# Moving the MLP gate's conditioning units of a streaming encoder layer into the MLP's own weight stream

## The chip, the cores and the metric

The kernel runs on the 8 cores of one Trainium2 chip. Every core holds 256 of the 2048 prompt positions (with a halo of 128 before them) and the 16 new frames of one of eight running streams, and reads all weights itself. The metric is the device time of the slowest core in microseconds; the median of the runs is what counts.

## The reference

One layer with two sub-layers, both modulated by a conditioning vector `c`:

```python
mod = jax.nn.silu(c) @ w_ada + b_ada                       # 1024 -> 6 x 1024
sh1, sc1, gt1, sh2, sc2, gt2 = jnp.split(mod, 6, axis=-1)
h = modulate(rms_norm(x, g_pre_mix), sh1, sc1)
# token mixing: one input projection, banded attention, conformer convolution, merge
x = x + gt1[:, None, :] * rms_norm(merged @ w_out, g_post_mix)
h2 = modulate(rms_norm(x, g_pre_ffn), sh2, sc2)
g_conv, new_ffn = causal_dwconv(h2 @ w_gate, ffn_hist, ffn_conv_w, ffn_conv_b)     # width 3
f = (jax.nn.gelu(g_conv, approximate=True) * (h2 @ w_up)) @ w_down                 # d_ff 2816
x = x + gt2[:, None, :] * rms_norm(f, g_post_ffn)
```

`D_MODEL` is 1024 and everything is float32. The change is about `gt2`, the gate of the MLP, which is needed only once `f` exists.

## The kernel before

**Weights as units.** Activations lie with features on the partitions, so a product is made a block of 128 output features (a tile) at a time. All weights are cut into 160 units of 1024x128 (eight blocks of 128x128); `STREAM` is their order and `UNIT[name]` the place of one in it. A conditioning unit is `("ada", part, k)`: part 0 to 5 in the order of the split above, k the output block; part 5 is the MLP's gate. In the MLP `("gate", i)` and `("up", i)` alternate for i = 0 to 21, and `("down", n)` follow. Before, the stream's end is: ... out 7 (unit 85), ada 5,0 to 5,7 (units 86 to 93), gate 0, up 0, gate 1, ... up 21 (94 to 137), down 0 to 21.

**The way of a unit.** SyncE's queue loads two units at a time (1 MB) into one of `RAW_PAIRS = 4` raw buffers (L518); pair n waits until both units of pair n-4 have been split. A float32 weight is used as two 16-bit parts: ScalarE makes the high part, float16 (`high_parts`, L869), then GpSimd (L559) or VectorE (L1114, `vector_lows`) the low part, bfloat16, raw minus high. `low_by_vector` says which: of `ada` 5 the odd k, of `up` the odd i but 1. Between out 5 and gate 0 (`whole_by_vector`) VectorE makes the high part too (L1111). There are 16 slots for split units. ScalarE and VectorE do the splits in between their other work, in program order and a number of units ahead: in the MLP `high_parts(UNIT["gate", i] + MLP_LEAD)` ahead of the tile's conv input and `high_parts(UNIT["up", i] + MLP_LEAD)` behind its gelu, with `MLP_LEAD = 12`; `vector_lows(UNIT["gate", i] + LEAD - 1)` ahead of VectorE's reading of gate i, with `LEAD = 10`.

**Products.** Activations are held as two float16 parts too, so a tile of 1024 input features is 24 matmuls (L577). A conditioning unit is 16 matmuls with four columns (L603, `ada_product`). The parts 2 to 4 are streamed between the other units ahead of the MLP; each is multiplied right behind the tile ahead of it (`late_products`) into four spare columns of that tile's PSUM bank, and whoever reads the tile (`made`) copies them to `ada_late`.

**Between out and the MLP.** For each of eight out tiles ScalarE writes the squares and the scaled tile (L1037 to L1039) and VectorE adds the squares (L1477); behind the one of the seventh tile it makes the coefficients of parts 4 and 3 (L1151 to L1172). In the code before, TensorE then does the eight products of part 5 into a bank of their own, of which the first waits for these coefficients (L599), with the row sums of the post norm (`token_sums`, L619) behind the second and the spreading of its result (`spread`, L630) behind the fifth. Root and reciprocal are made by ScalarE (L875) and VectorE (L1187 to L1192). Then comes the loop over eight feature blocks k, here called the x1 stage: VectorE scales by the norm and adds the residual (L1514, L1518), ScalarE writes the high part of `h2` and the squares and does a split, VectorE writes the low part of `h2` (L1507) and adds squares. TensorE multiplies the first five MLP units block by block as `h2` comes.

**The MLP loop.** The steps for each tile i, on VectorE and ScalarE in turn: VectorE scales the gate tile (L1554 to L1556) and writes the low part of the preceding product (L1545); ScalarE writes the conv's input (L1069 to L1071); VectorE convolves (L1563, L1565) and scales the up tile (L1574, L1575); ScalarE applies gelu (L1079); VectorE multiplies the two (L1586, "the product"); ScalarE writes its high part (L1082). At i = 0 VectorE makes the coefficients of part 5 ahead of the product. TensorE may be up to three tiles (six banks) ahead. In the down stage, tile 0 takes each product as it comes.

## Time and profile before

| | us |
|---|---|
| median of 3 runs (lowest, highest) | 490.96 (488.67, 491.11) |
| the profiled execution: its time | 489.17 |
| its slowest core, core 6: span | 487.4 |
| spans of the eight cores | 473.8 to 487.4 |
| TensorE busy | 406.3 (83%) |
| VectorE busy | 346.4 (71%) |
| ScalarE busy | 267.0 (55%) |
| GpSimd busy | 248.7 (51%) |

All rows are of core 6. Times in them count from the start of its span. PE is TensorE's matmuls, PEld its weight loads, DVE VectorE, ACT ScalarE, POOL GpSimd. The out tiles are made from 218 to 246 us, the x1 stage runs from 260 to 286, the MLP loop from 291 to 413, the down stage to 475.

### The profile page before, as it was taken

The numbers are of one execution on the slowest core, as the hardware profiler recorded it, in microseconds if no ns is written. First come the engines' busy times: TensorE is split into PE (matmuls) and PEld (weight loads), VectorE is DVE, ScalarE is ACT, GpSimd is POOL, SyncE is SP. The second block draws the span as 40 slices with busy tenths as digits, with TensorE's granted clock in tenths as the row PEclk, the third lists the DMA queues.
The fourth block names the chain that finished last, engine by engine and source line by source line (L and its number), as shares of the span: only waits on it lengthen the run. The fifth ranks groups of instructions, "written<-read, shape, count | busy, mean of one in ns | idle before, by whom it ended". The sixth has DMA issues, their size and how long they took to land.

```text
span 487.4 us, 9560 instructions; the slowest of 8 cores (473.8 to 487.4 us)
## 1 busy us (share of the span) xinstructions
PE 406.3 (83%) x3773; PEld 323.3 (66%) x3773; DVE 346.4 (71%) x743; ACT 267.0 (55%) x561; POOL 248.7 (51%) x119
## 2 busy tenths in 40 slices
PE   5346398899979969969934769999999997999993
PEld 5234276477757857757834557888888886888773
DVE  2799957867898995884987968867787887222305
ACT  3656539657655644934535635776777677432010
POOL 1356747998672891463457533566566533331001
PEclk9999789999998997997975989999999999998885
DMA  7986783778650881754666106556445654045002
GB/s 226 338 244 237 235 280 99 276 232 274 225 180 21 270 286 50 225 208 173 249 198 258 75 1 210 225 210 221 173 175 173 231 201 174 1 174 121 1 1 91
DMA packets 15197, 88.23 MB, mean 181 GB/s; under 512 B 3216, under 2 KB 4496, under 8 KB 4912
## 3 DMA queue, kind: packets, MB, share of 16 engines
q1 hardware_dynamic: 15008, 87.47, 52.5%
q8 instruction: 30, 0.49, 0.4%
q14 instruction: 15, 0.12, 0.1%
q10 hardware_dynamic: 144, 0.14, 0.1%
HBM read 86.14 MB, written 1.54 MB: 180 GB/s over the span
## 4 chain that ended last, share of the span: by engine, by line
PE 47%; DVE 32%; ACT 9%; issue 6%; DMA 4%; SPq 0%; DVEq 0%; ACTq 0%
PE banks L577 41%; DVE w_lo L1114 7%; DVE banks L1308 4%; ACT w_hi L869 3%; DMA xres<-in_x 3%; DVE banks L1565 3%; DVE h_words L1272 2%; DVE h_words L1507 2%; PE banks L603 2%; DVE banks L1563 2%; DMA raw<-in_w 1%; ACT conv_words L1069 1%; DVE banks L1586 1%; PE banks L704 1%; PE banks L630 1%
## 5 line engine op out<-in xcount | busy, mean ns | idle before, releaser
L559 POOL TENSOR_TENSOR w_lo<-raw,w_hi 128x1024 bf16<-128x1024 f32 x108 | 245.5, 2292 | 197.4 <-ACT w_hi L869 197.3
L577 PE MATMUL banks<-h_words,w_hi 128*128 128x276 f16 (+3 forms) x1184 | 226.8, 294 | 23.3 <-DVE h_words L1272 10.1
L869 ACT ACTIVATE w_hi<-raw 128x1024 f16<-128x1024 f32 x153 | 156.0, 1051 | 43.4 <-DMA raw<-in_w 43.3
L577 PE MATMUL banks<-h_words,w_lo 128*128 128x276 f16 (+3 forms) x592 | 173.7, 293 | 0.0
L577 PEld LDWEIGHTS banks<-h_words,w_hi 128*128 128x128 f16 x1184 | 116.8, 101 | 59.0 <-DVE h_words L1272 11.1
L1114 DVE TENSOR_TENSOR w_lo<-raw,w_hi 128x1024 bf16<-128x1024 f32 x52 | 80.6, 1563 | 8.0 <-ACT w_hi L869 7.7
L577 PEld LDWEIGHTS banks<-h_words,w_lo 128*128 128x128 bf16 x592 | 59.6, 101 | 16.2
L577 PE MATMUL banks<-shared,w_hi 128*128 128x272 f16 x352 | 67.8, 297 | 2.8 <-DVE shared L1545 2.8
L1308 DVE SCALAR_TENSOR_TENSOR banks<-glu,cst,banks 128x304 f32<-128x304 f32 x116 | 53.3, 532 | 0.0
L577 PE MATMUL banks<-shared,w_lo 128*128 128x272 f16 x176 | 52.3, 297 | 0.0
L577 PEld LDWEIGHTS banks<-shared,w_hi 128*128 128x128 f16 x352 | 36.4, 104 | 11.8 <-DVE shared L1545 3.1
L603 PE MATMUL banks<-cond,w_hi 128*128 128x4 f16 x384 | 24.0, 166 | 11.9 <-DVE mod L1156 8.3
L603 PEld LDWEIGHTS banks<-cond,w_hi 128*128 128x128 f16 x384 | 23.0, 100 | 13.5 <-issue 8.8
L577 PE MATMUL banks<-merged_words,w_hi 128*128 128x274 f16 x128 | 25.5, 301 | 4.7 <-DVE merged_words L1453 4.7
L1477 DVE TENSOR_TENSOR banks<-banks,gated 128x274 f32<-128x274 f32 (+1 forms) x15 | 6.6, 442 | 29.9 <-ACT gated L1092 29.9
L1563 DVE TENSOR_SCALAR banks<-conv_words,cst 128x274 f32<-128x274 f32 x22 | 12.4, 566 | 20.0 <-ACT conv_words L1071 20.0
L1079 ACT ACTIVATE conv_words<-banks 128x274 f32<-128x274 f32 x22 | 8.8, 399 | 31.3 <-DVE banks L1565 31.3
L603 PE MATMUL banks<-cond,w_lo 128*128 128x4 f16 x384 | 23.7, 165 | 0.0
L1565 DVE SCALAR_TENSOR_TENSOR banks<-conv_words,cst,banks 128x274 f32<-128x274 f32 x44 | 22.3, 507 | 1.6
L577 PE MATMUL banks<-att,w_hi 128*128 128x274 f16 x128 | 22.9, 280 | 0.5 <-DVE att L1437 0.4
L603 PEld LDWEIGHTS banks<-cond,w_lo 128*128 128x128 bf16 x384 | 21.6, 99 | 0.7
L577 PEld LDWEIGHTS banks<-shared,w_lo 128*128 128x128 bf16 x176 | 18.2, 104 | 4.4
(175 smaller groups left out, 488.1 us busy)
## 6 DMA issues: line engine op xcount, KB each, us to landing
raw<-in_w SPq DMA_DIRECT2D x80, 1024.0 KB, 6.2
xres<-in_x SPq DMA_DIRECT2D x2, 800.0 KB, 12.2
out_y<-xres SPq DMA_DIRECT2D x3, 272.0 KB, 2.2
cst<-in_consts SPq DMA_DIRECT2D x1, 485.0 KB, 4.9
out_y<-xres ACTq DMA_DIRECT2D x1, 136.0 KB, 2.0
out_y<-xres SPq DMA_DIRECT2D x1, 136.0 KB, 2.2
bias_s<-merged_words SPq DMA_DIRECT2D x8, 5.0 KB, 5.7
out_kp<-kk SPq DMA_DIRECT2D x1, 64.0 KB, 6.6
```

The source lines that it names most:

```text
L559: nc.gpsimd.tensor_tensor(w_lo[:, SLOT[u]], raw_unit(u), w_hi[:, SLOT[u]], ALU.subtract)\
L577: ins = pe.matmul(out, a[:, SLOT[u], wk, :], moving[:, xpart, k0 + n, cols], start=start and n == part == 0, stop=stop and n == len(tiles) ...
L603: ins = pe.matmul(out, a[:, SLOT[u], kt, :], cond4[:, kt, :], start=kt == 0 and a is w_hi, stop=kt == KD - 1 and a is w_lo)
L869: act.activation(w_hi[:, SLOT[u]], raw_unit(u), ACT.Copy).then_inc(hi_done, 1)
L1079: act.activation(gelu, gconv, ACT.Gelu_apprx_tanh).then_inc(gelu_ready, 1)
L1114: dve.tensor_tensor(w_lo[:, SLOT[u]], raw_unit(u), w_hi[:, SLOT[u]], ALU.subtract).then_inc(lo_vector, 1)
L1272: dve.scalar_tensor_tensor(out=h[:, 1, k, 0:S0], in0=hx[:, k, 0:S0], scalar=mod[:, 0, k, 0:1], in1=h[:, 0, k, 0:S0], op0=ALU.add, op1=ALU. ...
L1308: ins = dve.scalar_tensor_tensor(out=acc_c if j < TAPS - 1 else dw[:, c, :], in0=src, scalar=tap, in1=acc_c, op0=ALU.mult, op1=ALU.add)
L1477: ins = dve.tensor_tensor(acc[:, 0:n] if k == KD - 1 else total, sq[:, 0, 0:n] if k == 1 else total, sq[:, k, 0:n], ALU.add)
L1507: ins = dve.scalar_tensor_tensor(out=h2[:, 1, k, c], in0=xres[:, k, src], scalar=mod[:, 4, k, stream:stream + 1], in1=h2[:, 0, k, c], op0= ...
L1563: own.link(dve.tensor_scalar(gconv, src, tap, fconv_b[:, i:i + 1], ALU.mult, ALU.add))
L1565: ins = dve.scalar_tensor_tensor(out=gconv, in0=src, scalar=tap, in1=gconv, op0=ALU.mult, op1=ALU.add)
```

## The change

The eight units of part 5 leave their place ahead of gate 0. `("ada", 5, j)` now stands behind up 5, 7, 9, ... 19 (j = 0 to 7). All eight lows become GpSimd's. Each is multiplied behind its up tile, into the spare columns of that tile's bank, and copied by VectorE when it reads the tile. The coefficients of part 5 are made behind the MLP loop. `token_sums` and `spread` of the post norm stand directly behind the last out tile. Units from gate 0 on move: gate 0 is unit 86, up 3 is 93, up 5 is 97, ada 5,0 is 98, gate 6 is 99. `LEAD` and `MLP_LEAD` keep their values, which count units. Ahead of the x1 stage ScalarE no longer splits up to up 2, and in it the splits go to `UNIT["up", 3] + k` in place of `UNIT["up", 2] + k`.

```diff
+GATE_ADA = 4
...
-    order += [("ada", 5, k) for k in range(KD)]
     for i in range(FT):
         order += [("gate", i), ("up", i)]
+        if GATE_ADA <= i < GATE_ADA + 2 * KD and (i - GATE_ADA) % 2 == 1:
+            order += [("ada", 5, (i - GATE_ADA) // 2)]
...
+        if part == 5:
+            return False
...
-        if name[0] in ("in", "out"):
+        if name[0] in ("in", "out", "gate", "up"):
             tile = TILE[name]
...
-        elif name[0] == "ada" and 2 <= name[1] < 5:
+        elif name[0] == "ada" and name[1] >= 2:
             placed[u] = tile
...
-                if part == 5 and k == 0:
-                    pe.wait_ge(mod_ready, EARLY + 2)
...
-                while STREAM[u][0] == "ada" and STREAM[u][1] != 5:
+                while STREAM[u][0] == "ada":
                     ada_product(u)
...
-            for k in range(KD):
-                if k == 2:
-                    token_sums("post")
-                elif k == 5:
-                    spread("post")
-                ada_product(UNIT["ada", 5, k])
-
+            token_sums("post")
+            spread("post")
...
                         whole_tile(TILE[kind, i], UNIT[kind, i], h2, slice(0, HB)).then_inc(mm, 1)
+                        late_products(UNIT[kind, i])
...
-            high_parts(UNIT["up", 2])
             for k in range(KD):
...
-                high_parts(UNIT["up", 2] + k)
+                high_parts(UNIT["up", 3] + k)
...
-                vector_lows(UNIT["out", m] + LEAD - 1 if m < KD - 1 else UNIT["ada", 5, KD - 1])
+                vector_lows(UNIT["out", m] + LEAD - 1)
...
-                if i == 0:
-
-                    coefficients((5,), 0, KD, gate_coefs)
-                else:
+                if i > 0:
...
             product_low(FT - 1)
+            coefficients((5,), 0, KD, gate_coefs)
```

## Rows read from the trace of the kernel before

**Rows 1.** Busy time by stretches: PE, PEld, DVE, ACT, POOL, clock, DMA, GB/s.

```profile
267.00:291.00 24.00, 17.07 (x122) 13.07 (x121) 18.91 (x41) 13.60 (x30) 10.77 (x5) 0.87 0.12 44
...
351.00:363.00 12.00, 12.00 (x104) 9.94 (x102) 9.57 (x27) 7.60 (x19) 7.84 (x4) 1.00 0.53 197
```

**Rows 2.** Waits in the MLP, 303 to 411 us: total, times, longest.

```profile
DVE banks L1563 <- ACT conv_words L1071: 18.4, 20, 1.4
```

**Rows 3.** Timeline of VectorE, the conv's first instruction: start, duration, [idle <- releaser].

```profile
355.95 0.57 DVE L1563 TENSOR_SCALAR banks<-conv_words,cst 128x274 f32<-128x274 f32 x1 [0.61 <-ACT conv_words L1071]
...
361.24 0.57 DVE L1563 TENSOR_SCALAR banks<-conv_words,cst 128x274 f32<-128x274 f32 x1 [1.38 <-ACT conv_words L1071]
...
366.69 0.56 DVE L1563 TENSOR_SCALAR banks<-conv_words,cst 128x274 f32<-128x274 f32 x1 [0.61 <-ACT conv_words L1071]
```

**Rows 4.** The chain that ended last, one full unit on TensorE.

```profile
231.12 2.83 PE banks L577 x24
```

**Rows 5.** Timeline of TensorE: first and last of 32 conditioning matmuls; down stage.

```profile
230.17 0.17 PE L603 MATMUL banks<-cond,w_hi 128*128 128x4 f16 x1
...
230.95 0.17 PE L603 MATMUL banks<-cond,w_lo 128*128 128x4 f16 x1
...
413.79 0.64 PE L577 MATMUL banks<-shared,w_hi 128*128 128x272 f16 x2 [2.80 <-DVE shared L1545]
```

**Rows 6.** Timeline of VectorE at the end of the out stage.

```profile
249.92 3.02 DVE L1114 TENSOR_TENSOR w_lo<-raw,w_hi 128x1024 bf16<-128x1024 f32 x1
...
253.22 0.24 DVE L1151 TENSOR_TENSOR ada_sum<-ada_late,cst 128x16 f32<-128x16 f32 x2
...
254.15 0.44 DVE L1477 TENSOR_TENSOR acc<-banks,gated 128x274 f32<-128x274 f32 x1
```

**Rows 7.** Timeline of GpSimd, three places.

```profile
257.82 8.56 POOL L559 TENSOR_TENSOR w_lo<-raw,w_hi 128x1024 bf16<-128x1024 f32 x4 [5.96 <-ACT w_hi L869]
...
297.41 2.31 POOL L559 TENSOR_TENSOR w_lo<-raw,w_hi 128x1024 bf16<-128x1024 f32 x1 [9.59 <-ACT w_hi L869]
...
353.61 4.92 POOL L559 TENSOR_TENSOR w_lo<-raw,w_hi 128x1024 bf16<-128x1024 f32 x2 [1.81 <-ACT w_hi L869]
```

**Rows 8.** Timeline of ScalarE, two splits of the out stage.

```profile
238.99 1.06 ACT L869 ACTIVATE w_hi<-raw 128x1024 f16<-128x1024 f32 x1 [3.56 <-DMA raw<-in_w]
...
245.82 1.06 ACT L869 ACTIVATE w_hi<-raw 128x1024 f16<-128x1024 f32 x1 [1.15 <-DMA raw<-in_w]
```

**Rows 9.** Timeline of VectorE in the x1 stage: start, held instructions, end.

```profile
259.90 0.45 DVE L1514 TENSOR_TENSOR banks<-work,banks 128x274 f32<-128x274 f32 x1 [1.86 <-PE banks L630]
...
260.74 1.33 DVE L1522 TENSOR_TENSOR h_words<-mod,h_words 128x16 f16<-128x16 f32 x1
...
262.35 4.07 DVE L1507 SCALAR_TENSOR_TENSOR h_words<-xres,mod,h_words 128x258 f16<-128x258 f32 x2
...
285.49 0.45 DVE L1477 TENSOR_TENSOR acc<-banks,gated 128x274 f32<-128x274 f32 x1
```

**Rows 10.** Timeline of VectorE: MLP tile 0, one later tile, the last product.

```profile
296.48 0.17 DVE L1151 TENSOR_TENSOR ada_sum<-banks,cst 128x16 f32<-128x16 f32 x1
...
297.26 2.50 DVE L1586 SCALAR_TENSOR_TENSOR banks<-conv_words,up_shift 128x256 f32<-128x256 f32 x2
...
352.67 0.64 DVE L1586 SCALAR_TENSOR_TENSOR banks<-conv_words,up_shift 128x256 f32<-128x256 f32 x2
353.22 1.22 DVE L1114 TENSOR_TENSOR w_lo<-raw,w_hi 128x1024 bf16<-128x1024 f32 x1
...
412.12 0.64 DVE L1586 SCALAR_TENSOR_TENSOR banks<-conv_words,up_shift 128x256 f32<-128x256 f32 x2
```

**Rows 11.** Timeline of ScalarE, the same later tile.

```profile
353.43 0.39 ACT L1082 ACTIVATE shared<-banks 128x272 f16<-128x272 f32 x1
353.70 1.06 ACT L869 ACTIVATE w_hi<-raw 128x1024 f16<-128x1024 f32 x1
...
355.02 0.51 ACT L1069 ACTIVATE conv_words<-conv_words,gate_shift 128x256 f32<-128x256 f32 x1 [0.17 <-DVE gate_shift L1556]
```

More of the change, by code:

```diff
@@ L232 @@
          "end": (4, FC, FC // 4)}
-ADA_COL = {0: 0, 1: 32, 2: 64, 4: 96, 3: 128, 5: 160}
+ADA_COL = {0: 0, 1: 32}
 TOKEN_COL = 504
@@ L347, in streaming_layer @@
         ada_sum = sb("ada_sum", [P, 3, KD, 2])
-        ada_late = sb("ada_late", [P, 3, KD, 4])
+        ada_late = sb("ada_late", [P, 4, KD, 4])
         mod = sb("mod", [P, 6, KD, 2])
@@ L489, in ada_columns @@
         def ada_columns(part, k0, k1):
-            if 2 <= part < 5:
+            if part >= 2:
                 return ada_late[:, part - 2, k0:k1, :].rearrange("p k n -> p (k n)")
             at = ADA_COL[part]
-            return psum[:, ADA_EARLY if part < 2 else ADA_LATE, at + 4 * k0:at + 4 * k1]
+            return psum[:, ADA_EARLY, at + 4 * k0:at + 4 * k1]
         def raw_unit(u):
@@ L633, in spread @@
                 if kind == "end":
-                    pe.wait_ge(mod_ready, EARLY + 3)
                     for c in range(4):
@@ L1523, in _ @@
                 if k > 1:
-                    if k == 2:
-                        dve.wait_ge(ada_mm, sum(name[0] == "ada" for name in STREAM))
                     add_squares("ffn", k - 2, x1_sq)
```

## Prediction

> **What bounds the kernel now.** I read the busy time by stretches first [rows 1]. In the MLP (351 to 363 us) TensorE is busy all the time at the full granted clock, which looks like its bound. VectorE is busy 9.57 of 12 us. In the stage that makes the MLP's input (267 to 291 us) TensorE has gaps, VectorE is busy 18.9 of 24 us and the DMA hardly runs. Then I read what ended the waits in the MLP [rows 2]: VectorE waits 20 times for ScalarE's last conv input, some 0.9 us each. So VectorE and ScalarE hand each MLP tile to and fro, and this loop has a length of its own. From conv to conv it is 5.29 us behind an odd tile (355.95 to 361.24) and 5.45 behind an even one (361.24 to 366.69), 10.74 for two [rows 3]. TensorE needs 2.83 us for the 24 matmuls of a unit [rows 4], 5.65 for gate and up of one tile, 11.3 for two. It began ahead and would end early: when it has done what it can of the first down tile it waits 2.80 us for the last product of VectorE [rows 5]. Both are thus near the bound, and the loop decides the end. The down stage behind it is TensorE's alone.
>
> **What is removed ahead of the MLP.** The eight units' 128 small matmuls start about 25 ns apart (32 from 230.17 to 230.95) [rows 5], 0.4 us a unit. They lie in stretches in which TensorE is idle anyway, so their leaving gives nothing. What can gain is the path that sets the post norm: VectorE's sum of squares, which ends at 254.6 us.
>
> VectorE does casts and lows for 86 to 93 back to back from 231 to 253 us; 3.02 us for one low, against 1.23 alone, shows it held up while GpSimd runs a low [rows 6, 7]. Of them 87, 89 and 91 leave it. Unit 93 is then the fourth up unit, whose low is still VectorE's, and it needs ScalarE's split. ScalarE's times are set by transfers: it waits for raw data at 238.99 and takes the last pair at 245.82 us [rows 8]. I keep these, since the transfers are paced by the lows of the units 82 to 85, which do not move. ScalarE's squares of the last two out tiles stay at 246.8 and 247.6. GpSimd, though, now has all of 86 to 92, then 94 and 95, at 2.13 us: 91 ends at 244.4, 92 at 246.5. VectorE's low of 93 is then 246.5 to 247.75, its squares end at 248.2, and then come five small coefficient instructions, of which most have two SBUF inputs. (Held instructions in this trace are of that kind; the conv, with one such input, takes 0.57 us beside a running low at 355.95 [rows 3, 7].) GpSimd is in 94 from 247.8 to 249.9 and in 95 to 252.05. If two of the small ones are caught, once by each low, the sum starts at 252.85 instead of 254.15: gain 1.3 us. If none is caught the sum can start at 248.8: gain 5.3 us. I take 1.3, since the held instructions in this trace are held to the end of the low that runs [rows 9].
>
> **The x1 stage** (from 259.90 to the sum at 285.49 start, 285.94 end) [rows 9]. Of it about 10.5 us are VectorE held by GpSimd: 4.07 instead of 0.63 us for the low words of one tile of h2 (two instructions, 0.63 the pair at its shortest), 1.33 instead of 0.2 for the shift, and three more pairs at 2.0 to 3.9. GpSimd does four lows in a row from 257.82, and five more in the stage [rows 7]. The change removes ScalarE's four splits ahead of the stage and starts the others behind the fourth tile (gate 5, then up 5 of VectorE, the first conditioning unit, gate 6, up 6). That leaves three holds (two of 1.4 to 1.9 and one of 0.5 us). An unheld tile takes 1.8 us; eight tiles with these holds and the three last squares end 19.7 us after the start, against 26.0. Gain 6.3 us, with the first part 7.6. If the remaining lows held it as now, the gain would be about 3; if none held, 10.
>
> **First MLP tile.** VectorE's low of 1.23 us ahead of it [rows 10] goes to the second tile, which is counted in that tile's step below; the coefficients (0.78 us, 296.48 to 297.26) go behind the loop, where VectorE is idle; and the hold of 1.86 us on the product (2.50 for 0.64) goes, since GpSimd's low of 297.41 is no longer there. Together 3.8 us. The second tile's step then starts 11.4 us earlier: at 288.35, against 299.76.
>
> **What is added to the MLP.** TensorE: 8 x 0.4 = 3.3 us. From the last input tile of the first five units (290.8 now, 283.2 then) it has 1.8 + 39 x 2.83 + 3.3 us, and 7.8 for the 66 matmuls of the first down tile: about 406.5 us, so it is not the last. VectorE: eight copies of 128x4, 0.13 us each, 1 us. ScalarE: eight splits more. Its lookahead counts units, so at tiles 6, 8, ... 20 the call ahead of the gate does two splits instead of one, and that call is on the loop. I write T for the end of the preceding tile's product. From [rows 3, 10, 11] (T = 353.31): ScalarE's output copy at T+0.12, split at T+0.39, the next can start 0.95 later. With one split and VectorE's low ahead, conv input at T+1.71, conv at T+2.64, product at T+4.81, end T+5.45. Without the low: conv at T+2.28, end T+5.09. With two splits the conv input starts at T+2.39, conv at T+3.32, the product at T+5.49, end T+6.13 if nothing holds it.
>
> But by the stream's order, at tiles 6 to 16 GpSimd has three lows in a row there: the gate unit split at the end of the tile before, and both units of the double call. Now two take 4.92 us from T+0.30 [rows 7], as VectorE's own low goes first, and end at T+5.22. So the third runs from T+5.22 to T+7.35 and catches the product at T+5.49. A held 256-column instruction ends some 0.4 us behind the low: T+7.77, 1.64 us more. It does not help if the product starts first: at 297.26 the product began 0.15 us ahead of the low and its small second half was still held 2.1 us, the pair 2.50 us [rows 10]. The Trainium skill (SBUF — State Buffer, Reading the diagram) says that the port pair of VectorE and GpSimd is an exclusive lock, taken by whoever starts first for a whole instruction, and that a vector instruction with two SBUF inputs is concerned. By it the order of the two starts decides which half of the product waits, and a low that starts 0.3 us later would hold the small half for some 1.9 us. The holds in this trace agree.
>
> The steps of tiles 1 to 21: 5.45, 5.09, 5.2, 5.65, 5.22 (26.6); then five pairs of 7.77 + 5.22 (65.0); tile 16 7.77, 17 5.22, 18 6.13 (its units are GpSimd's and VectorE's, no hold), 19 5.58, tile 20 8.76 (two lows on VectorE with one of GpSimd between them, then a hold), 21 5.45. In all 130.5 us, against 113.0 now (299.76 to 412.76). The transfers have slack: the closest pair is issued behind VectorE's low at an even tile and is wanted 8.7 us later, against 6.2 us to land.
>
> **Sum.** -7.6 (to the sum of the ffn norm) -3.8 (first tile) +17.5 (the 21 steps) = +6.1 us; the last product at 418.8 instead of 412.76. The down stage has the same work. TensorE waits longer ahead of it, but its first matmuls there are already at the 1.2 GHz level now, so no price is added. The profiled execution has a span of 487.4 us and a time of 489.2; that gives 495.3. The median of the three is 1.8 us above this execution, so I forecast 497.0 us.
>
> **Rivals.**
> *The third low holds nothing* (faster). If GpSimd's third low slips past the product, or its lows find room earlier, six holds of 1.64 us and some 2.1 of tile 20 vanish: 17.5 becomes 5.6, the sum -5.8 us, 485 us. TensorE, ready at 406.5, would allow it. For it speaks that the product is asked for only 0.27 us behind the start of the third low; against, the row at 297.26. It decides where the six holds are shorter than 0.6 us each: then the time is that of before. Chance 0.22.
> *The early sum is not held* (near the same). The post norm gains 5.3 instead of 1.3, so +2.1 us and 493 us. For it: the held coefficient row now is 0.12 us and nothing shows these at a running low. Chance 0.17.
> *The gain of the x1 stage is smaller.* The remaining lows hold it as now (gain 3), or the MLP's data come late: +9.5 us, 500.5 us. Chance 0.12.
> *Nothing net*: holds in the MLP about half of mine: 491. Chance 0.07.
> *The forecast*: 0.42, its own range 494 to 500.
>
> The Trainium skill (TensorE: Matmul & The Clock Gate, Part 1) says that the array's clock falls to half after idling. The rows agree: 0.87 of full in 267 to 291, with gaps [rows 1]. With longer waits ahead of the down stage that would add 2 us at most, and the MLP, now at 1.00, has gaps for TensorE only near its end.
>
> **Chances.** Half a per cent, 2.5 us, is about what a measurement of this kernel tells from no change. Slower: 0.42 + 0.12 + half of 0.17 = 0.62. Same: the rest of 0.17 and 0.07, less a little to the faster side, 0.15. Faster 0.23. The range from 484.5 to 502 leaves out less than 2 in 10: the loop without holds is just inside, as is the smaller gain ahead.
>
> **What would show it.** The sum of squares of the post norm 1 to 5 us earlier; the x1 stage 20 us long in place of 26, with no four lows in a row; the first product 0.64 us long; in the MLP at even tiles from 6 on two splits ahead of the conv input, three lows of GpSimd in a row and a product of about 2.3 us; two tiles take 13.0 us in place of 10.74; TensorE with idle time near the MLP's end. It is wrong if the product at even tiles stays at 0.64 us, if the x1 stage keeps its 26 us, or if transfers become what ScalarE waits for in the MLP.

## The result, and the profile after

The changed kernel takes 496.88 us (median of 4 runs, 496.48 to 498.52) against 490.14 for the kernel before beside it (488.67 to 491.11): a ratio of 1.0137, 95% interval 1.0099 to 1.0175. It is slower by 6.7 us; 497.0 was forecast. In some executions cores show a lower granted clock than the others and the time is some per cent longer; ratios with an interval are taken from the fast ones alone, medians from all. The profiled execution took 498.52 us, its slowest core, core 5, has a span of 496.7, and the spans of the eight go from 483.8 to 496.7.

The first part of the profile's page of after, core 5 (busy time, share of the span, instructions):

```profile
PE 422.3 (85%) x3773; PEld 331.5 (67%) x3773; DVE 340.0 (68%) x743; ACT 270.4 (54%) x565; POOL 259.6 (52%) x123
```

VectorE is busy for 6 us less than before and the kernel is slower: the sum of busy time isn't what moved. Where it moved is read between anchors that both programs have, on each of the eight cores. The anchors are instructions on VectorE: the first addition of squares in the out stage, the last one, the first x1 instruction, the last addition of the FFN norm, the end of the product of tile 0, the end of the product of tile 21. Medians of the eight cores, in us:

| stretch | before | after | difference | forecast |
|---|---|---|---|---|
| post norm's squares, to their last addition | 21.2 | 20.1 | -1.1 | -1.3 |
| from there to the first x1 instruction | 5.3 | 4.9 | -0.4 | 0 |
| x1 stage | 26.04 | 20.4 | -5.6 | -6.3 |
| to the end of product 0 | 13.2 | 10.8 | -2.5 | -3.8 |
| 21 steps of the MLP loop | 113.05 | 129.1 | +16.0 | +17.5 |
| from product 21 to the end | 68.9 | 70.3 | +1.4 | 0 |
| all | 247.7 | 255.4 | +7.6 | +6.1 |

The terms add up to +7.8, since the median of sums isn't the sum of medians. The x1 stage and the loop agree to 0.15 us over the eight cores of each kernel. Of the others the first spreads by up to 3.9 us, the one to product 0 by 1.4, and the one to the end by 6.6 in before (68.1 to 74.6).

**The loop.** Timeline of VectorE, after, core 5, products and convs of tiles 10 to 12:

```profile
342.35 2.26 DVE L1575 SCALAR_TENSOR_TENSOR banks<-conv_words,up_shift 128x256 f32<-128x256 f32 x2
...
346.89 0.57 DVE L1555 TENSOR_SCALAR banks<-conv_words,cst 128x274 f32<-128x274 f32 x1 [1.38 <-ACT conv_words L1066]
...
349.06 0.64 DVE L1575 SCALAR_TENSOR_TENSOR banks<-conv_words,up_shift 128x256 f32<-128x256 f32 x2
349.61 1.22 DVE L1109 TENSOR_TENSOR w_lo<-raw,w_hi 128x1024 bf16<-128x1024 f32 x1
...
353.00 0.57 DVE L1555 TENSOR_SCALAR banks<-conv_words,cst 128x274 f32<-128x274 f32 x1 [1.28 <-ACT conv_words L1066]
...
355.17 2.27 DVE L1575 SCALAR_TENSOR_TENSOR banks<-conv_words,up_shift 128x256 f32<-128x256 f32 x2
```

ScalarE and GpSimd in the same tiles:

```profile
350.09 2.00 ACT L865 ACTIVATE w_hi<-raw 128x1024 f16<-128x1024 f32 x2
...
352.68 0.28 ACT L1066 ACTIVATE conv_words<-conv_words,gate_shift 128x2 f32<-128x2 f32 x1
```

```profile
346.06 2.13 POOL L563 TENSOR_TENSOR w_lo<-raw,w_hi 128x1024 bf16<-128x1024 f32 x1 [1.89 <-ACT w_hi L865]
350.00 7.00 POOL L563 TENSOR_TENSOR w_lo<-raw,w_hi 128x1024 bf16<-128x1024 f32 x3 [1.80 <-ACT w_hi L865]
```

Behind the odd tile's product (end 349.70) stand two splits in one gap, 2.00 us, and the conv comes 3.30 us behind that end. GpSimd has three lows in a row, from 350.00 to 357.00. The product asks at 355.17, when the third runs, and ends 0.44 us behind it, at 357.44. From product end to product end that step (tile 12) is 7.74 us and the next (tile 13) 5.09; in the kernel before the same two are 5.10 and 5.65, the sum being the 10.74 of [rows 3]. So the steps of tiles 6, 8, ... 16 are longer by 2.6 us each, and the odd ones between them shorter by 0.55, as VectorE's own low no longer stands there: 2.1 us for two tiles. The step of tile 20 is longer by 3.1 us and that of tile 18 by 0.7. With 0.8 less in the other steps these are the 16 us.

**Ahead of the MLP.** Timeline of VectorE, after, core 5: the end of the post norm's squares, and the start, the two holds and the end of the x1 stage.

```profile
255.75 0.45 DVE L1472 TENSOR_TENSOR banks<-banks,gated 128x274 f32<-128x274 f32 x1
256.11 1.64 DVE L1146 TENSOR_TENSOR ada_sum<-ada_late,cst 128x16 f32<-128x16 f32 x2
...
258.15 2.09 DVE L1161 SCALAR_TENSOR_TENSOR mod<-mod,cst 128x16 f32<-128x16 f32 x1
...
260.35 0.45 DVE L1472 TENSOR_TENSOR acc<-banks,gated 128x274 f32<-128x274 f32 x1
...
265.65 0.45 DVE L1509 TENSOR_TENSOR banks<-work,banks 128x274 f32<-128x274 f32 x1 [1.86 <-PE banks L632]
...
274.50 2.00 DVE L1502 SCALAR_TENSOR_TENSOR h_words<-xres,mod,h_words 128x258 f16<-128x258 f32 x2 [0.18 <-ACT h_words L1047]
...
279.50 3.86 DVE L1502 SCALAR_TENSOR_TENSOR h_words<-xres,mod,h_words 128x258 f16<-128x258 f32 x2 [0.18 <-ACT h_words L1047]
...
285.59 0.44 DVE L1472 TENSOR_TENSOR acc<-banks,gated 128x274 f32<-128x274 f32 x1
...
292.30 0.44 DVE L1530 COPY acc<-banks 128x272 f32<-128x272 f32 x1 [3.34 <-PE banks L632]
```

On core 5 two coefficient instructions are caught, once by each low of GpSimd (255.51 and 258.09, 2.12 us each), so the last addition starts 4.60 us behind the one ahead of them (255.75). The x1 stage has two holds left of the many of before [rows 9].

**The down stage.** Timeline of TensorE, after, core 5, and its busy time in the stretch:

```profile
423.16 0.63 PE L581 MATMUL banks<-shared,w_hi 128*128 128x272 f16 x2 [4.92 <-DVE shared L1537]
427.56 0.64 PE L581 MATMUL banks<-shared,w_hi 128*128 128x272 f16 x2 [3.54 <-DVE shared L1537]
```

```profile
423.00:435.00 12.00, 8.30 (x50) 5.82 (x51) 3.76 (x13) 8.60 (x16) 5.97 (x3) 0.63 0.25 88
```

In the kernel before, the same stretch of core 5 was one of full clock:

```profile
423.00:435.00 12.00, 12.00 (x106) 10.15 (x104) 2.71 (x3) 2.93 (x5) 1.29 (x1) 1.00 0.55 177
```

TensorE had more work in the MLP (3.3 us by the prediction's estimate) but a loop that is 16 us longer, so it runs dry. It waits 4.92 and 3.54 us for the last products and restarts both times at the 1.2 GHz level (0.63 us for two matmuls; 0.41 for such a pair at 417.71).

The size depends on the clocks of the cores. On a second chip before took 484.3 us in its profiled execution, with all eight cores at full clock in the MLP, and 483.95 in another; the two shortest of after took 493.15 and 493.35, 9.1 us more. But these aren't equal clocks: in the one of 493.15 us that was profiled, six of after's eight cores have a mean of 0.81 in most of the MLP.

### The profile page after: what moved, and what is told of

It reads as the page before. It is cut to its first block, busy times and chain, and to the rows that moved or that the text cites. A ratio compares the mean times of both kernels' runs of the same rounds, so it can differ in the third digit from the quotient of the medians.

```text
span 496.7 us, 9567 instructions; the slowest of 8 cores (483.8 to 496.7 us)
## 1 busy us (share of the span) xinstructions
PE 422.3 (85%) x3773; PEld 331.5 (67%) x3773; DVE 340.0 (68%) x743; ACT 270.4 (54%) x565; POOL 259.6 (52%) x123
## 4 chain that ended last, share of the span: by engine, by line
PE 42%; DVE 28%; ACT 15%; issue 7%; DMA 6%; SPq 0%; DVEq 0%; ACTq 0%
PE banks L581 35%; ACT w_hi L865 8%; DVE w_lo L1109 6%; DVE banks L1557 5%; DMA raw<-in_w 4%; DMA xres<-in_x 3%; DVE banks L1555 3%; ACT conv_words L1064 2%; DVE h_words L1267 2%; PE banks L704 2%; PE banks L605 2%; DVE mod L1161 1%; PE banks L632 1%; PE banks L621 1%; DVE h_words L1502 1%
## 5 line engine op out<-in xcount | busy, mean ns | idle before, releaser
L563 POOL TENSOR_TENSOR w_lo<-raw,w_hi 128x1024 bf16<-128x1024 f32 x112 | 256.4, 2309 | 200.4 <-ACT w_hi L865 200.4
L581 PE MATMUL banks<-h_words,w_hi 128*128 128x276 f16 (+3 forms) x1184 | 239.3, 304 | 15.7 <-DVE h_words L1267 8.6
L865 ACT ACTIVATE w_hi<-raw 128x1024 f16<-128x1024 f32 x157 | 159.5, 1052 | 38.1 <-DMA raw<-in_w 38.0
L581 PE MATMUL banks<-h_words,w_lo 128*128 128x276 f16 (+3 forms) x592 | 179.7, 303 | 0.0
L581 PEld LDWEIGHTS banks<-h_words,w_hi 128*128 128x128 f16 x1184 | 119.9, 104 | 55.5 <-DVE h_words L1267 9.8
L1109 DVE TENSOR_TENSOR w_lo<-raw,w_hi 128x1024 bf16<-128x1024 f32 x48 | 73.3, 1543 | 10.8 <-ACT w_hi L865 10.7
L581 PE MATMUL banks<-shared,w_hi 128*128 128x272 f16 x352 | 63.6, 285 | 10.1 <-DVE shared L1537 10.1
L581 PE MATMUL banks<-att,w_hi 128*128 128x274 f16 x128 | 27.1, 314 | 0.0
L1575 DVE SCALAR_TENSOR_TENSOR banks<-conv_words,up_shift 128x256 f32<-128x256 f32 (+1 forms) x44 | 24.0, 590 | 2.0
L621 PE MATMUL banks<-ones,acc 128*69 128x1 f32 (+3 forms) x40 | 5.1, 249 | 21.2 <-DVE acc L1472 13.5
```

Of the source, the lines that this page charges most:

```text
L563: nc.gpsimd.tensor_tensor(w_lo[:, SLOT[u]], raw_unit(u), w_hi[:, SLOT[u]], ALU.subtract)\
L581: ins = pe.matmul(out, a[:, SLOT[u], wk, :], moving[:, xpart, k0 + n, cols], start=start and n == part == 0, stop=stop and n == len(tiles) ...
L621: ins = pe.matmul(psum[0:width, ROWS[kind], TOKEN_COL + c:TOKEN_COL + c + 1], acc[:, at[c]:at[c] + width], ones[:, 0:1], start=True, stop= ...
L865: act.activation(w_hi[:, SLOT[u]], raw_unit(u), ACT.Copy).then_inc(hi_done, 1)
L1109: dve.tensor_tensor(w_lo[:, SLOT[u]], raw_unit(u), w_hi[:, SLOT[u]], ALU.subtract).then_inc(lo_vector, 1)
L1575: ins = dve.scalar_tensor_tensor(out=prod[:, cols], in0=up_scaled[:, cols], scalar=up_shift[:, stream:stream + 1], in1=gelu[:, act_cols], ...
```

## The experiments

The loop lengths below are those of cores whose granted clock was 1.00 in the MLP; on the chip of C1, C2, E1 to E4, E6 and E8 some cores of most executions had a mean of 0.81 there, and what they show is told at E1. On that chip the kernel before took 498.7 us (median of 7 runs, beside E1 to E4) and 498.07 (6 runs, beside C1, E6 and E8), and its shortest execution 483.95. These medians, and that of C1, depend on how many executions had cores at a lowered clock, so the times of single edits say little there; the loops of cores at full clock, which agree to 0.1 us, are what the argument rests on.

**Theory A**: the loop is longer because GpSimd's third low in a row holds the product. **Theory B**: it is longer because two splits of ScalarE stand in one gap ahead of the conv's input.

**C1, C2: both kernels again, for the other runs to be held against.**

> The changed kernel once more, beside the kernel before on the same chip, and with a profile of the kernel before from the same chip (c2). In the runs of the chip used for e1 to e4 some cores show a granted clock of 0.81 through the MLP loop, where the loop of e1 is 131 instead of 119.5 us, set by TensorE. Theory A with this: the changed kernel's loop is 129 us on every core at either clock, the loop of the kernel before is 113 at full clock and about 128 where the clock is 0.81; so beside it on such a chip the changed kernel is only 1 to 5 us slower, less than the 6.7 us of the first comparison. If the 16 us of the loop come on top of the slow clock: 12 us or more slower.

> The kernel before, for its trace on this chip: the 21 steps take 113 us on cores whose clock is 1.00 in the loop and some 125 to 130 us on cores where it is 0.81.

After: 499.21 us (493.15 to 502.46, 5 runs); before: 484.3, 496.5 and 496.72. At full clock the loops are those of the first chip, 129.05 us (two cores of after) and 113.0 (all eight of before). The expectation of C1 missed at the lowered clock: on the six cores of after with 0.81 the loop takes 132.0 to 132.9 us, not 129. What it takes there in the kernel before isn't known, since no core of C2's profiled execution had a lowered clock in the loop: the 125 to 130 us of both expectations stay untested.

**E1: the gelu stays in PSUM**, so the product has one SBUF input instead of two.

```diff
-                act.activation(gelu, gconv, ACT.Gelu_apprx_tanh)...
+                act.activation(gconv, gconv, ACT.Gelu_apprx_tanh)...
...
-        scalar=up_shift[:, stream:stream + 1], in1=gelu[:, act_cols],
+        scalar=up_shift[:, stream:stream + 1], in1=gconv[:, act_cols],
```

> The changed kernel with gelu written in place over the conv in PSUM, so that VectorE's product has one SBUF input instead of two; splits, lows and their order are as they were. Theory A (the loop is long because GpSimd's third low in a row holds the product): the products at tiles 6 to 16 fall from 2.26 to 0.64 us, an even step from 7.73 to 6.13 us, odd steps stay 5.09, tile 20 loses about 1.5 us, the 21 steps fall from 129.0 to about 117.5 us, the time by about 11 us to 486. Theory B (ScalarE's two splits ahead of the conv input make it long): no change of the steps beyond 0.2 us each, 497.

Measured: 494.1 us (490.25 to 496.28; 486 was expected), loop 119.48, 9.6 us shorter. Every product is unheld; the one of an even tile, VectorE, core 3:

```profile
349.52 0.63 DVE L1575 SCALAR_TENSOR_TENSOR banks<-conv_words,up_shift,banks 128x256 f32<-128x256 f32 x2
```

GpSimd's lows and ScalarE's double split are where they were. Theory A holds for 9.6 of the 16 us, 2 less than it expected: tile 20 keeps its 8.49 us instead of losing 1.5, as what is held there is VectorE's low and not the product, and the odd steps are 5.16 for 5.09. B can't explain one of the 9.6. It does have a share in what is left: an even step takes 6.11 us, and 5.42 once its double split is parted as well (E8). But on the other cores of the same execution the loop took 131 to 133 us. Busy time of core 3, then of core 0, from 351 to 363 us:

```profile
351.00:363.00 12.00, 12.00 (x116) 9.99 (x115) 8.46 (x25) 8.97 (x22) 9.49 (x6) 1.00 0.57 207
```

```profile
351.00:363.00 12.00, 12.00 (x100) 9.31 (x99) 8.69 (x22) 7.91 (x17) 8.61 (x4) 0.81 0.57 210
```

At a mean clock of 0.81 TensorE gets 100 matmuls done in 12 us in place of 116, has no gap, and is the bound. The slowest core counts, and it is one of these: the time of 494.1 us is 5 below C1's median, but no lower than C1's two shortest (493.15 and 493.35). So on this chip a gain of E1 in time isn't shown; its gain in the loop at full clock is.

**E2: the second split of a gap moved behind the conv's input** (B's remedy alone).

```diff
-                high_parts(UNIT["gate", i] + MLP_LEAD)
+                high_parts(min(UNIT["gate", i] + MLP_LEAD, highs[0]))
...
                                [:, :, period - HT:period], ACT.Copy)
+                high_parts(UNIT["gate", i] + MLP_LEAD)
```

> The changed kernel with at most one split ahead of the conv input; the second one of a double call is made behind the tails, in the 1.48 us in which ScalarE waits for the conv. Theory A: the even step has its conv 0.67 us earlier, but the third low still starts behind the second, at T+5.2, and holds the product or its small half until T+7.35; even steps 7.4 to 7.7 us, tiles 18 and 20 gain 0.7 each, in all 1.5 to 3 us, 494 to 495.5. Theory B: each of the eight double calls loses 0.67 us or more, 5.4 us in all, 491.5.

Measured: 493.22 us (491.57 to 494.69), loop 128.13, only 0.9 us shorter. VectorE and GpSimd, core 1:

```profile
351.34 0.57 DVE L1556 TENSOR_SCALAR banks<-conv_words,cst 128x274 f32<-128x274 f32 x1 [0.62 <-ACT conv_words L1066]
...
353.52 2.71 DVE L1576 SCALAR_TENSOR_TENSOR banks<-conv_words,up_shift 128x256 f32<-128x256 f32 x2
```

```profile
349.00 7.19 POOL L563 TENSOR_TENSOR w_lo<-raw,w_hi 128x1024 bf16<-128x1024 f32 x3 [1.81 <-ACT w_hi L865]
```

The conv is earlier, as B wants (2.2 us behind the preceding product in place of 3.3), and the product waits the longer: it ends at 356.23, just behind the third low (356.19). The hold absorbs what the gap gave. B's 5.4 us are refuted as the effect of this edit alone. The gain is also under A's 1.5 to 3 us: the even steps are 7.51 us, as A said, but tile 20 got longer, 9.49 for 8.52. The time is 6 us below C1's median and level with C1's two shortest (493.15 and 493.35), as a loop 0.9 us shorter would have it.

**E3: the conditioning units behind even tiles**, so that the double split falls where VectorE makes a low of its own.

```diff
-GATE_ADA = 4
+GATE_ADA = 5
```

> The changed kernel with one number changed: the conditioning units stand behind up 6, 8, ... 20 in place of 5, 7, ... 19. As many double calls, as many lows on GpSimd. By the stream's order a double call then has one unit of VectorE and one of GpSimd, and no tile has three GpSimd lows ahead of its product. Theory A: steps alternate 6.13 (odd tiles, double call) and 5.64 us, 11.8 for two instead of 12.83; the 21 steps come to 122.7 us instead of 129.0, the time falls by about 6 us to 490.5. Theory B or a price per unit on GpSimd: within 1 us of 497.

Measured: 495.55 us (491.61 to 514.43, 5 runs), loop 122.23; A gave 122.7. GpSimd and VectorE, core 0:

```profile
346.97 4.91 POOL L563 TENSOR_TENSOR w_lo<-raw,w_hi 128x1024 bf16<-128x1024 f32 x2 [1.81 <-ACT w_hi L865]
352.41 2.14 POOL L563 TENSOR_TENSOR w_lo<-raw,w_hi 128x1024 bf16<-128x1024 f32 x1 [0.53 <-ACT w_hi L865]
```

```profile
351.48 0.83 DVE L1575 SCALAR_TENSOR_TENSOR banks<-conv_words,up_shift 128x256 f32<-128x256 f32 x2
...
355.54 0.57 DVE L1555 TENSOR_SCALAR banks<-conv_words,cst 128x274 f32<-128x274 f32 x1 [2.32 <-ACT conv_words L1066]
```

The lows are no longer three in a row. The product asks 0.4 us ahead of the end of the second (351.88) and is done before the next begins: 0.83 us. The double split is still there (the wait of 2.32 us). Two tiles take 11.68 us, against 12.83 in after and 10.74 in before. With one number changed and no work saved, 6.8 us of the loop at full clock are gone. The times spread by 23 us, so a gain in them isn't shown.

**E4: all eight lows to VectorE**, to see whether taking them from GpSimd is a remedy.

```diff
         if part == 5:
-            return False
+            return True
```

> The changed kernel with the eight conditioning lows on VectorE, 120 us of its time in the loop being idle waits, and GpSimd eight lows lighter. If GpSimd's load is the trouble, faster by some us. Theory A: no, since the two VectorE lows ahead of an even tile let one GpSimd low in between, 3.26 us are gone before the second, the conv starts at T+5.95, and the third GpSimd low still ends behind the product's start: even steps about 9.1 us, two tiles 14.2 instead of 12.83, the 21 steps about 136 us, the time about 504.

Measured: 502.58 us (500.02 to 502.87), loop 138.1. VectorE, core 6:

```profile
346.95 4.29 DVE L1109 TENSOR_TENSOR w_lo<-raw,w_hi 128x1024 bf16<-128x1024 f32 x2
```

Two lows need 2.4 us alone; between them one of GpSimd holds the second. It is the worst of the kernels, and the loop is near A's 136 us, but not by A's steps: an even step is 8.72 us for 9.1, its product is not held (0.64 to 0.83 us), and tile 4 has such a step too. What costs here is the held low, not a held product.

**E5: E1's edit on the kernel before.** Does it need the change?

> The kernel before with gelu written in PSUM, which is all that is changed. Theory A: its first product loses the hold (2.50 to 0.64 us) and seven products lose 0.2 us, so VectorE and ScalarE would end some 3.3 us earlier; TensorE then has no wait of 2.8 us ahead of the down stage left and becomes the bound there. The time falls by 2.5 to 3 us against the kernel before on cores at full clock, and not at all where the clock is 0.81 in the loop. Thus of the 11.6 us that this edit takes from the loop of e1, only some 1.5 are in the loop of the kernel before. Rival: the PSUM operand makes every product cheaper by a fixed amount whatever GpSimd does: both loops fall alike.

Measured on another chip: 486.39 us (10 runs, 482.8 to 488.48) against 487.85 (13 runs), ratio 0.9951, 0.9918 to 0.9985: a small gain, clear of noise. VectorE, core 3, tile 0:

```profile
294.57 0.62 DVE L1586 SCALAR_TENSOR_TENSOR banks<-conv_words,up_shift,banks 128x256 f32<-128x256 f32 x2
295.11 2.85 DVE L1114 TENSOR_TENSOR w_lo<-raw,w_hi 128x1024 bf16<-128x1024 f32 x1
```

The first product is free of its 1.86 us [rows 10], but VectorE's low behind it now meets GpSimd's and is held (2.85 for 1.22). The loop has 113.45 us in place of 113.05: seven steps are 0.2 us shorter, as expected, but the first has 7.06 in place of 5.44. So the 1.5 us expected in the loop are missing, and only the lead ahead of it is won: product 0 ends 1.3 us sooner in the median of the cores, 1.9 on the best. The rival, a fixed gain for every product in both kernels, is refuted: this loop doesn't fall and that of E1 falls by 9.6.

**E6: the coefficients of parts 4 and 3 behind the reciprocal of the norm**, not ahead of the last addition of squares.

```diff
-                if m == KD - 2:
-                    coefficients((4, 3), 0, KD, shift_coefs)
...
             reciprocal_root("post")
+            coefficients((4, 3), 0, KD, shift_coefs)
```

> The changed kernel with the coefficients of parts 4 and 3 made behind the reciprocal of the post norm, where VectorE waits 1.86 us for TensorE, instead of ahead of the last addition of squares. Theory A (small instructions with two SBUF inputs are held by the lows of the last pair): from the end of the addition of tile 6 to that of the last 0.45 us or so instead of 5.05, the sum of the post norm some 4 us earlier against the first square, nothing lost behind it; the time 3 to 4 us lower than the changed kernel's. Rival: the coefficients are still held behind the reciprocal or push the x1 stage: within 1 us.

Measured: 491.62 us (489.87 to 492.69). VectorE, core 0:

```profile
244.68 0.44 DVE L1472 TENSOR_TENSOR banks<-banks,gated 128x274 f32<-128x274 f32 x1
245.22 0.45 DVE L1472 TENSOR_TENSOR acc<-banks,gated 128x274 f32<-128x274 f32 x1
...
247.13 1.72 DVE L1183 TENSOR_TENSOR banks<-token 69x4 f32<-69x4 f32 x1
```

The last addition starts 0.54 us behind the one before it, in place of 4.60. A low finds another instruction of the norm (1.72 for 0.17), and the x1 stage starts 6.0 us behind the addition in place of 4.9. From the first addition of squares to the first x1 instruction core 0 takes 20.6 us; the median of E6's cores is 23.0, against 24.9 in after on the first chip and 23.0 in C1 on this one. So the net gain of the path is 0 to 2 us, with no work removed, and not the 3 to 4 expected; the time is 1.6 us below C1's two shortest. The hold on the coefficients can be avoided, but another takes part of its place.

**E7: the kernel after without the splits inside the x1 stage.** ScalarE makes them up behind it.

```diff
             for k in range(KD):
...
-                high_parts(UNIT["up", 3] + k)
```

> The changed kernel without ScalarE's splits inside the x1 stage, so that GpSimd has no low there; tile 0 and 1 of the MLP make them up. Theory A: the x1 stage falls from 20.4 to 15 or 16 us, since no low words are held any more and ScalarE comes sooner, and the MLP's first tiles grow by four or five splits of 0.95 us on the loop and by their lows, 5 to 10 us; in all near the changed kernel. If the 26 to 20.4 us of the changed kernel had another cause than holds, such as TensorE's first tiles, it stays at 20 us.

Measured: 488.48 us (one run, on the chip of E5; before 487.85, 13 runs), x1 stage 15.58 us on every core, product 0 8.5 us behind it in place of 10.1 to 11.5; loop unchanged, 129.1. ScalarE and VectorE, core 3:

```profile
276.39 2.93 ACT L865 ACTIVATE w_hi<-raw 128x1024 f16<-128x1024 f32 x3
```

```profile
278.82 0.44 DVE L1529 COPY acc<-banks 128x272 f32<-128x272 f32 x1 [0.99 <-PE banks L632]
```

I had expected the three missing splits to come back as a delay. They didn't: ScalarE is idle there between its root of the norm and the first conv input, and VectorE waits for TensorE (0.99 us; in after 3.34 on core 5). Between the anchors this one line is worth about 7 us; on the time there is one run to go by.

**E8: E1, E2 and E6 together.**

> The changed kernel with gelu in PSUM, the second split of a double call behind the tails, and the coefficients behind the reciprocal. VectorE and ScalarE alone would need about 112 us for the 21 steps; TensorE's matmuls, eight units more than before, then set them: about 116.5 us at full clock (e1: 119.5), about 131 where the clock is 0.81. With the earlier post norm 6 us less than e1 on cores at full clock, 3 to 4 us where the clock is low: about 490 us on the chip of e1, and on any chip below the kernel before by 5 us or more.

Measured: 490.8 us (478.24 to 500.06, 6 runs; before 498.07 beside it). Loop 115.25 at full clock and 132 to 133 at 0.81, where TensorE is without a gap. In its shortest execution every core has a mean clock of 0.92 or more; it took 478.24, against 483.95 and 484.3 of before: 1.2% less.

**E9: E8 and E7 together.**

> This kernel is the kernel after with four edits: the gate's gelu kept in PSUM, the second split of a gap moved behind the tails, coefficients(4,3) later, and no splits inside the x1 stage. The three earlier edits together measured 490.8 us at the median and a loop of 115.3 us at full clock. If the x1 stage is held by each split that stands in it, as the run without those splits showed (15.6 us instead of 20.4, and 8.5 us instead of 10 to 11.5 from the last x1 to the end of product tile 0), this kernel comes out 6 to 8 us below the three edits together, on cores of equal clock: x1 stage 15.6, first product 8 to 9 us behind it, loop 115 to 116, and 2.5 to 3% below the kernel before. The rival: TensorE, which bounds the loop once products are no longer held, begins its units no earlier, so the 2 to 3 us gained ahead of the first product come back in the loop (117 to 118 us) and the gain is 4 to 5 us.

Measured on a third chip: 478.13 us (5 runs, 475.2 to 497.38) against 492.25 (13 runs), ratio 0.9694, 0.964 to 0.9748: 3% below the kernel before. The x1 stage is 15.58 and product 0 is 8.49 behind it on all cores, as expected. The loop isn't: 122.5 to 124.6 us, in place of 115 to 118. VectorE's products are all 0.63 us. Busy time of core 4, two stretches:

```profile
303.00:315.00 12.00, 12.00 (x93) 9.45 (x91) 9.58 (x29) 9.23 (x22) 10.48 (x5) 0.88 0.77 289
...
351.00:363.00 12.00, 12.00 (x104) 9.46 (x103) 8.51 (x24) 8.92 (x21) 9.22 (x5) 0.85 0.75 259
```

TensorE has no gap and a mean clock between 0.84 and 1.00 in these stretches, so it sets the loop. At full clock the stretches of E8 on the other chip show 116 and 117 matmuls. Whether the loop would then be 115 or 117 us stays open. The gain over E8 in time does too, as E8 ran on another chip.

**E10: E7's edit on the kernel before.** Did the x1 stage need the move of the units at all?

> This kernel is the kernel before without the splits inside the x1 stage; they are made up behind the root of the FFN norm. It asks whether the 5.6 us that the change gained in the x1 stage needed the move of the gate units at all. If the holds come from the splits of the tiles of the x1 stage alone, the stage falls from 26.0 to 20 or less, seven splits (about 6.7 us of ScalarE) fill its idle 6 us before the first gate, and the loop stays at 113: 3 to 4 us below the kernel before, faster by 0.6 to 0.8%. The rival: the made-up splits bring GpSimd's lows together ahead of the first product, whose two parts are then held, and the product of tile 0 ends 3 to 5 us later than now behind the last x1: no difference within 0.5%.

Measured: 489.22 us (10 runs, 487.92 to 493.03) against 492.25, ratio 0.9959, 0.9928 to 0.999. The x1 stage falls from 26.04 to 19.75 us, by more than in the change. Then the made-up splits arrive together. ScalarE, GpSimd and VectorE, core 5:

```profile
282.06 6.72 ACT L869 ACTIVATE w_hi<-raw 128x1024 f16<-128x1024 f32 x7
```

```profile
283.17 13.73 POOL L559 TENSOR_TENSOR w_lo<-raw,w_hi 128x1024 bf16<-128x1024 f32 x6 [15.54 <-ACT w_hi L869]
```

```profile
292.69 4.25 DVE L1585 SCALAR_TENSOR_TENSOR banks<-conv_words,up_shift 128x256 f32<-128x256 f32 x2
```

The first product is held for 3.6 us and its end comes 16.0 us behind the stage, in place of 12.6 to 13.8. The loop is 114.7 to 118.0, with a clock of 0.88 to 0.97. Both theories were right in their part: the stage gains 6.3, about 3 go at once, and the gain lies at 0.4%. There is no trace of the kernel before from this chip, so how much of the longer loop is its lower clock and how much the edit isn't shown.

## Why the prediction was right, and where it was not

**The MLP loop, right in mechanism, 1.5 us too large.** Two splits in one gap at even tiles, three lows in a row, and a product held until 0.4 us behind the third: all are in the rows, and E1 and E2 separate them. The double split alone is worth 0.9 us as the kernel stands (E2), the hold 9.6 (E1). They overlap: the double split is worth 0.9 us under the hold and 4.2 with the hold gone (E1 to E8). E3 gets 6.8 by moving the units by one tile, E8 13.8 by all edits. The forecast had the long steps of tiles 6 to 18 right within 0.04 us, but not tile 20 (8.52 for 8.76), where VectorE's two lows take 4.29 us for 2.4, as said, and the product isn't held after all. The short ones were too long, 5.09 for 5.22: the forecast added 0.13 us for the copy of `ada_late`, and the steps with a copy take what the same steps without one take in before (5.09 and 5.10). That is 0.13 in each such step, about 0.9 of the 1.5 us; tile 20 and the long steps make up the rest.

**What holds the product.** E1 is the direct trial: the same product, at the same place beside the same lows, takes 2.26 us with both inputs in SBUF and 0.63 with one in PSUM. The Trainium skill (SBUF — State Buffer, Reading the diagram) has the port pair that VectorE and GpSimd share as an exclusive lock that matters for a vector instruction with two SBUF inputs. The trace agrees.

**The x1 stage, right: -5.6 for -6.3.** The holds are two, not three, but the longer is 3.86 us: both of its instructions are caught, by two lows in a row. What was not seen is that as much can be had without the move. The stage takes 26.04 us with ScalarE's splits ahead of it and inside it (before), 20.4 with those inside alone (after), 19.75 with those ahead alone (E10, where no unit moves) and 15.58 with neither (E7). That last is 10.5 us shorter than before, which is what the prediction had counted as held.

**The post norm, right on this chip: -1.1 for -1.3.** Two small instructions are held as said on seven cores of eight: the last addition starts 4.6 us behind the one before it. Core 4, with 2.86 us there and 17.0 us in all for the 21 of before, is nearer to the rival, an early sum. In C1 it isn't the exception: six cores of eight have 2.7 to 2.8 us, and the stretch is 3.0 us shorter than in C2 (17.9 for 20.9, medians, both without the last addition itself). So how many holds there are is settled by small shifts in time, and that seven cores had two of them in the first comparison is in part luck.

**The first tile, missed: -2.5 for -3.8.** The step that failed is the unstated one that nothing else on this path moves: it put VectorE's wait for the spreading at no change. The spreading of the norm's result waits behind MLP matmuls in TensorE's queue, which run at the 1.2 GHz level after a wait of 5.66 us (3.96 before). VectorE's wait for it was 0.99 us (core 0) or 2.19 (core 6) before and is 2.2 (core 2) to 3.34 after. Where it is 2.19 in both (core 6 of before, core 2 of after), product 0 is at 13.82 and 10.06, a gain of 3.76, which is the term as forecast. The missing 1.2 us are thus in the wait. That it is longer because TensorE has less left to do at the end of a shorter x1 stage is argued, not shown; E7, where the wait is 0.99, shows that a still shorter stage needn't pay them.

**The down stage, missed: +1.4 for 0.** The step that failed is "its first matmuls there are already at the 1.2 GHz level now, so no price is added". That was read on core 6 (0.64 us for two matmuls); on core 5 of before the same two, behind a wait of 2.86 us, take 0.41, at full clock. Before had one wait of 2.80 us; after has three, 1.62, 4.92 and 3.54, and two restarts at that level, with a mean clock of 0.63 over 12 us. The prediction named 2 us at most for it and didn't add it. With it, the sum would have been nearer to the +7.6 of the cores.

**The sum.** +6.1 forecast, +7.6 between the anchors, +6.7 in the medians. The three don't measure the same thing. The profiled executions are 9.35 us apart (489.17 and 498.52), the medians 6.7, and the time ahead of the first anchor, which lies before nearly all that the change touches, ranges over the cores from 227.6 to 236.6 us in before and from 230.0 to 240.1 in after. In the slowest core of before (core 6, 74.6 us behind product 21, where most have 68.1 to 68.9) a clock of 0.81 in the down stage adds to its time. That the median came out at the forecast to 0.1 us is luck in part: misses of +2.7 us or so (first tile, down stage) and of -1.5 (loop) stand against each other, and the forecast was added to a median of 490.96 where the one beside the result is 490.14.

**The rivals.** "The third low holds nothing" is refuted (at tiles 6, 8, ... 16 the product takes 2.3 us). "The early sum is not held" is half true on one core of the first comparison and on six of eight in C1. "The gain of the x1 stage is smaller" was true by 0.7 us, not 3.

## What to carry to other kernels

A lookahead that counts units changes when a unit is put into the stream: somewhere two splits fall into one gap and three lows into one row. Find the instruction on the loop that has two SBUF inputs, and give it one in PSUM, or shift the stream by one tile, before moving work to another engine. Splits that stand in a stage bound by VectorE cost more than themselves, through the lows that they release; put them where ScalarE and VectorE both wait for TensorE, and few at a time: seven in a row held the first product by 3.6 us (E10).

## What the runs showed of the hardware

- The granted clock of a core can have a mean of 0.81 through most of the MLP (core 0 of E1, 100 matmuls in 12 us for 116), with no gap in TensorE, while other cores of the same chip, and of the same die (cores 2 and 3), have 1.00. The same kernel then takes 131 to 133 us for a loop of 119.5. A loop that something else bounds hides most of this: that of after has 129 us at 1.00 and 132 to 133 at 0.81 (C1). For the kernel before, 113 at 1.00, no trace has it at 0.81. What sets it off isn't shown by the runs.
- On the chip of E9 and E10 nearly all stretches of the MLP lie between 0.84 and 1.00. The length of the loop depends on the chip: E8's is 115.3 and E9's, with the same work, 123.
- A hold passes on. With the product freed in E5, the next instruction with two SBUF inputs, VectorE's own low, took 2.85 us for 1.22.
